# Value products of two dilated heads issued together, each head in its own half of the array's columns

### What does this kernel compute?

```python
def dilated_mixture(q, k, v):
    outs, lses = [], []
    for g, (window, dil) in enumerate(DIL_PATTERNS):          # 3 groups
        sl = slice(g * 4, (g + 1) * 4)                        # 4 heads of width 64
        o, l = dilated_group(q[:, :, sl], k[:, :, sl], v[:, :, sl], dil, window // (2 * dil))
        outs.append(o)
        lses.append(l)
    o = jnp.stack(outs, axis=0)
    wts = jax.nn.softmax(jnp.stack(lses, axis=0), axis=0)
    return jnp.sum(o * wts[..., None], axis=0).reshape(B, T, 256)

# in the mixer
merged = sigmoid(ga) * (ya @ w_pa) + sigmoid(gb) * (yb @ w_pb) + sigmoid(gc) * (yc @ w_pc)
```

### What was edited?

The steps `pv` of branch C go from one for each of four head indices to one for each of two pairs of head indices. The two heads of a pair write the two halves of the bank's partitions, and their matmuls alternate in the order of issue. The timeline has the pairs after the second `turn` of each. `probT` gets two more tiles, in unused columns of `zone_q1`, so that the transposed probabilities of two head indices are held at once. ScalarE copies out one tile of 128 partitions for each pair in place of two of 64 partitions. The counts in the semaphore waits follow.

```diff
-        GATE0: [("turn", "C", 0)], GATE0 + 1: [("pv", "C", 0), ("score", "C", 1), ("soft", "C", 1)],
-        GATE0 + 2: [("turn", "C", 1)], GATE0 + 3: [("pv", "C", 1), ("score", "C", 2), ("soft", "C", 2)],
-        GATE0 + 4: [("turn", "C", 2)], GATE0 + 5: [("pv", "C", 2), ("score", "C", 3), ("soft", "C", 3)],
-        GATE0 + 6: [("turn", "C", 3)], GATE0 + 7: [("pv", "C", 3)],
+        GATE0: [("turn", "C", 0)], GATE0 + 1: [("score", "C", 1), ("soft", "C", 1)],
+        GATE0 + 2: [("turn", "C", 1)], GATE0 + 3: [("pv", "C", 0), ("score", "C", 2), ("soft", "C", 2)],
+        GATE0 + 4: [("turn", "C", 2)], GATE0 + 5: [("score", "C", 3), ("soft", "C", 3)],
+        GATE0 + 6: [("turn", "C", 3)], GATE0 + 7: [("pv", "C", 1)],
...
-        probT = zone_t[:, :].rearrange("p (s k t) -> p s k t", s=4, k=TT)
+        probT = [z.rearrange("p (k t) -> p k t", k=TT)
+                 for z in [zone_t[:, i * 512:i * 512 + 512] for i in range(4)]
+                 + [zone_q1[:, (6 + 2 * i) * T:(8 + 2 * i) * T] for i in range(2)]]
...
-                        sp.wait_ge(S["pv_pe"], l * 12 + 12)
+                        sp.wait_ge(S["pv_pe"], l * 10 + 10)
...
-                            pe.wait_ge(S["turn_v"], l * N_TURN + turn_no("C", n, 2) + 1)
+                            pe.wait_ge(S["turn_v"], l * N_TURN + turn_no("C", 2 * n + 1, 2) + 1)
...
-                            m = n % 2
                             for g in range(C_GROUPS):
-                                hd = g * C_HEADS + n
                                 for kt in range(TT):
-                                    last = pe.matmul(o[m * DH:m * DH + DH, 0:T], v_of["C"][:, kt, hd * DH:hd * DH + DH],
-                                                     probT[:, g, kt, :], start=(g == 0 and kt == 0),
-                                                     stop=(g == C_GROUPS - 1 and kt == TT - 1))
+                                    for m in range(2):
+                                        hd = g * C_HEADS + 2 * n + m
+                                        last = pe.matmul(o[m * DH:m * DH + DH, 0:T], v_of["C"][:, kt, hd * DH:hd * DH + DH],
+                                                         probT[3 * m + g][:, kt, :], start=(g == 0 and kt == 0),
+                                                         stop=(g == C_GROUPS - 1 and kt == TT - 1))
...
-                            m = n % 2
-                            nc.scalar.activation(y_of["C"][m * DH:m * DH + DH, n // 2, :], bank[7][m * DH:m * DH + DH, 0:T],
-                                                 ACT.Copy).then_inc(S["y_s"], 1)
+                            nc.scalar.activation(y_of["C"][:, n, :], bank[7][:, 0:T], ACT.Copy).then_inc(S["y_s"], 1)
...
-                            s = part if br == "C" else n % 4
+                            s = 3 * (n % 2) + part if br == "C" else n % 4
...
-                                dve.wait_ge(S["pv_pe"], l * 12 + 8 + n)
+                                dve.wait_ge(S["pv_pe"], l * 10 + 8 + n // 2)
```

More of the change, by code:

```diff
@@ L791, in _ @@
                             if n > 0:
-                                pe.wait_ge(S["y_s"], l * 8 + n)
+                                pe.wait_ge(S["y_s"], l * 6 + n)
                             for kt in range(TT):
@@ L796, in _ @@
                                     last = pe.matmul(o[m * DH:m * DH + DH, 0:T], v_of["A"][:, kt, hd * DH:hd * DH + DH],
-                                                     probT[:, hd % 4, kt, :], start=(kt == 0), stop=(kt == TT - 1))
+                                                     probT[hd % 4][:, kt, :], start=(kt == 0), stop=(kt == TT - 1))
                         elif br == "B":
@@ L801, in _ @@
                             if n == 0:
-                                pe.wait_ge(S["y_s"], l * 8 + 4)
+                                pe.wait_ge(S["y_s"], l * 6 + 4)
                                 pe.wait_ge(S["unit_s"], l * N_UNITS + 12)
@@ L806, in _ @@
                             for kt in range(TT):
-                                last = pe.matmul(o[:, 0:T], v_of["B"][:, kt, n * P:n * P + P], probT[:, n % 4, kt, :],
+                                last = pe.matmul(o[:, 0:T], v_of["B"][:, kt, n * P:n * P + P], probT[n % 4][:, kt, :],
                                                  start=(kt == 0), stop=(kt == TT - 1))
@@ L814, in _ @@
                             else:
-                                pe.wait_ge(S["y_s"], l * 8 + 4 + n)
-                            m = n % 2
+                                pe.wait_ge(S["y_s"], l * 6 + 4 + n)
                             for g in range(C_GROUPS):
-                                hd = g * C_HEADS + n
                                 for kt in range(TT):
-                                    last = pe.matmul(o[m * DH:m * DH + DH, 0:T], v_of["C"][:, kt, hd * DH:hd * DH + DH],
-                                                     probT[:, g, kt, :], start=(g == 0 and kt == 0),
-                                                     stop=(g == C_GROUPS - 1 and kt == TT - 1))
+                                    for m in range(2):
[3 more added lines that the diff above has]
+                                                         stop=(g == C_GROUPS - 1 and kt == TT - 1))
                         last.then_inc(S["pv_pe"], 1)
@@ L841, in _ @@
                         if n == 8:
-                            pe.wait_ge(S["y_s"], l * 8 + 8)
+                            pe.wait_ge(S["y_s"], l * 6 + 6)
                         if n > 0:
@@ L1154, in _ @@
                     elif kind == "pv":
-                        act.wait_ge(S["pv_pe"], l * 12 + pv_no(br, n) + 1)
+                        act.wait_ge(S["pv_pe"], l * 10 + pv_no(br, n) + 1)
                         if br == "A":
@@ L1404, in _ @@
                             o = {"A": bank[4 + n % 2], "B": bank[5], "C": bank[5 + part % 2]}[br]
-                            s = part if br == "C" else n % 4
+                            s = 3 * (n % 2) + part if br == "C" else n % 4
                             dve.wait_ge(S["turn_pe"], l * N_TURN + no + 1)
                             if br == "A" and n >= 4:
-                                dve.wait_ge(S["pv_pe"], l * 12 + (n - 4) // 2 + 1)
+                                dve.wait_ge(S["pv_pe"], l * 10 + (n - 4) // 2 + 1)
                             elif br == "B":
-                                dve.wait_ge(S["pv_pe"], l * 12 + 4)
+                                dve.wait_ge(S["pv_pe"], l * 10 + 4)
                             elif br == "C":
-                                dve.wait_ge(S["pv_pe"], l * 12 + 8 + n)
-                            V.tensor_copy(probT[:, s, :, :].rearrange("p k t -> p (k t)"), o[:, :]).then_inc(S["turn_v"], 1)
+                                dve.wait_ge(S["pv_pe"], l * 10 + 8 + n // 2)
+                            V.tensor_copy(probT[s].rearrange("p k t -> p (k t)"), o[:, :]).then_inc(S["turn_v"], 1)
                     elif kind == "inv":
```

### What does the profiler show before the change?

One profiled execution on the slowest core, in us unless ns is written; L12 is line 12 of the kernel. 1 busy time (PEld: TensorE's weight loads), 2 busy tenths in 40 slices (PEclk: granted clock), 3 DMA queues, 4 the chain that ended last, 5 costly groups with the idle time before them and its releaser, 6 DMA issues.

```text
span 1224.3 us, 18454 instructions
## 1 busy us (share of the span) xinstructions
PE 1157.6 (95%) x6844; PEld 800.6 (65%) x6844; DVE 561.1 (46%) x1008; ACT 365.0 (30%) x669; POOL 80.2 (7%) x72
## 2 busy tenths in 40 slices
PE   4999999999979999999979999999999799999996
PEld 4988888889964444444459888888889744444443
DVE  3487865543553222222255878664534442222223
ACT  4455543323431111111044545523324411111111
POOL 2131110010000000000013211100000000000000
PEclk9999999999989999999989999999999899999999
DMA  9793432326669699999567533322156776999991
GB/s 312 211 303 138 138 138 69 104 79 238 269 274 381 236 410 422 424 426 424 212 233 221 185 138 127 133 85 104 69 217 263 311 312 260 406 426 427 424 425 47
DMA packets 82427, 306.77 MB, mean 251 GB/s; under 512 B 22608, under 2 KB 32912, under 8 KB 69168
## 3 DMA queue, kind: packets, MB, share of 16 engines
q1 hardware_dynamic: 81072, 303.37, 64.2%
q0 software_dynamic: 992, 1.35, 0.6%
q10 hardware_dynamic: 288, 1.05, 0.2%
HBM read 305.33 MB, written 2.95 MB: 252 GB/s over the span
## 4 chain that ended last, share of the span: by engine, by line
PE 83%; DVE 6%; issue 4%; SPq 3%; DMA 2%; ACT 2%; DVEq 0%; ACTq 0%
PE bank L702 25%; PE bank L945 18%; PE bank L976 9%; PE bank L914 6%; PE bank L848 6%; PE bank L993 3%; PE bank L869 3%; SPq L459 2%; PE bank L764 2%; PE bank L820 2%; DMA copies<-in_na_rpb 1%; PE bank L785 1%; PE bank L874 1%; PE bank L950 1%; PE bank L715 1%
## 5 line engine op out<-in xcount | busy, mean ns | idle before, releaser
L1287 DVE TENSOR_TENSOR w_lo<-ring,w_hi 128x1024 fp32r<-128x1024 f32 x148 | 183.7, 1257 | 181.9 <-ACT w_hi L1054 180.8
L702 PE MATMUL bank<-xn_hi,w_hi 128*128 128x256 f32 x832 | 210.9, 291 | 5.7 <-DVE xn_lo L1307 5.7
L945 PE MATMUL bank<-ring,zone_p 128*64 128x512 f32 x928 | 209.4, 594 | 2.1 <-DVE zone_p L1533 2.1
L1054 ACT ACTIVATE w_hi<-ring 128x1024 fp32r<-128x1024 f32 x148 | 154.2, 1057 | 182.5 <-PE bank L702 157.2
L702 PE MATMUL bank<-xn_lo,w_hi 128*128 128x256 f32 x832 | 205.6, 284 | 0.0
L702 PEld LDWEIGHTS bank<-xn_hi,w_hi 128*128 128x128 f32 x832 | 160.4, 193 | 13.9 <-issue 6.8
L702 PEld LDWEIGHTS bank<-xn_lo,w_hi 128*128 128x128 f32 x832 | 160.7, 193 | 0.2
L945 PEld LDWEIGHTS bank<-ring,zone_p 128*64 128x64 f32 x928 | 69.3, 137 | 129.7 <-issue 129.7
L702 PE MATMUL bank<-xn_hi,w_lo 128*128 128x256 f32 x832 | 116.8, 283 | 0.0
L976 PE MATMUL bank<-ring,zone_t 128*64 128x512 f32 x512 | 113.4, 595 | 0.0
L702 PEld LDWEIGHTS bank<-xn_hi,w_lo 128*128 128x128 f32 x832 | 107.5, 192 | 0.0
(11 more groups left out here) (214 smaller groups left out, 1472.4 us busy)
## 6 DMA issues: line engine op xcount, KB each, us to landing
ring<-in_w SPq DMA_DIRECT2D x90, 2048.0 KB, 12.4
ring<-in_w_in SPq DMA_DIRECT2D x32, 2048.0 KB, 8.6
early<-in_w SPq DMA_DIRECT2D x6, 2048.0 KB, 10.1
ring<-in_w_o SPq DMA_DIRECT2D x8, 1024.0 KB, 8.4
ring<-in_w SPq DMA_DIRECT2D x6, 1024.0 KB, 6.8
ring<-in_w_pa SPq DMA_DIRECT2D x2, 2048.0 KB, 7.4
ring<-in_w_pb SPq DMA_DIRECT2D x2, 2048.0 KB, 7.5
zone_b<-copies SPq DMA_DIRECT2D x48, 64.0 KB, 2.7
```

What stands on the lines that cost most here:

```text
L702: last = pe.matmul(o, lhs, rhs, start=(first and k == ks[0] and w is w_h and x_ is xn_hi3), stop=(done and low == 1 and k == ks[-1]))
L945: last = pe.matmul(o[i * CAP:i * CAP + CAP, :], xgT[:, k, i * CAP:i * CAP + CAP], w[i][:, k, :], start=(k == 0), stop=(k == KD - 1))
L1054: nc.scalar.activation(part_of(w_hi, n, half), weights_of(n, half), ACT.Copy).then_inc(S["hi_s"], 1)
L1287: V.tensor_tensor(part_of(w_lo, n, half), weights_of(n, half), part_of(w_hi, n, half).bitcast(F32), ALU.subtract).then_inc(S["lo_v"], 1)
```

### What were the times without the change?

| | before |
|---|---|
| time, median of 3 runs | 1226.23 us (1224.14 to 1227.42) |
| time of the profiled execution | 1226.01 us |
| span of the profiled execution | 1224.3 us |
| mean granted TensorE clock | 0.985 |
| TensorE matmul busy | 1157.6 us (95%) |
| VectorE busy | 561.1 us (46%) |
| ScalarE busy | 365.0 us (30%) |
| DMA, mean over the span | 251 GB/s |
| share of TensorE in the chain that ended last | 83% |

### Faster or slower?

New time over old: 0.9911, so faster.

| | before | after |
|---|---|---|
| time, median | 1226.14 us (1224.14 to 1227.42, 4 runs) | 1215.07 us (1214.28 to 1215.79, 4 runs) |
| ratio to before | | 0.9911, 95% interval 0.9894 to 0.9928 |
| time and span of the profiled execution | 1226.01, 1224.3 us | 1214.28, 1212.6 us |
| mean granted TensorE clock | 0.985 | 0.982 |
| TensorE matmul busy | 1157.6 us | 1146.2 us |

The kernel became 11.07 us faster, and TensorE is busy 11.4 us less with the same 6844 records. In the changed kernel the C value product is L822, the branch projection L850, the mask of the C scores L760, the C scores L766, the transposes L787.

A forecast was written before the change was run, and what follows sets the result against it. The prediction took TensorE to bound the gate units. A gain of 2.45 to 2.75 us per pair, two pairs in each of two layers, gave 9.8 to 11 us off and a forecast of 1215.5 us, range 1212 to 1221 us.

The forecast's parts named there:

- TensorE bounds the gate units: Gate units: TensorE runs one step after the other, and C value products, 2.73 us each, are on the chain that ended last.
- Two halves run side by side: C value products: two heads in separate column halves overlap, as in the A branch, where 8 records take 1.01 us.
- the lower of the two prices: Pair of C heads, 24 records: nearer 2.75 us if part of the A branch's 1.01 us is start-up paid once.
- The price of 3.03 us: Pair of C heads: cost of its 24 records at the A branch's pace of 0.126 us each.
- The gain of a pair: C value products: two heads cost 5.48 us before, so pairing them saves 2.45 to 2.75 us for each pair.
- the total of 9.8 to 11 us: Whole kernel: the gain of 2.45 to 2.75 us for each pair, with two pairs in each of two layers.
- The softmax keeps its cover: Next head's softmax: unit and branch work before the transposes stays untouched by the removed product; nothing else on TensorE's path grows.
- The early expert loads move forward with TensorE: Early expert loads: they wait for the last value product, ending some 5 us earlier per layer, and don't eat the gain.
- The way to the other side: C pairs: no overlap, exposed weight loads, some 3 us added per pair, 12 us in all; slower by over 0.3%: chance 0.02.

### Why was the prediction right?

The main cause of the 11.07 us is that the second head of each pair runs wholly beside the first, in the other half of the array's columns, on the engine that sets the end, so that two products of 2.74 us in each layer go. A pair of heads takes 2.74 us on TensorE, as one head did before, and without the second head's products the step still took 2.73 us and the kernel 1215.23 us against 1215.07 us. With both heads put in the same half, their order of issue and place kept, the step took 5.33 us and the kernel 1226.93 us, the time of before (1226.07 us).

- **TensorE bounds the gate units, and the C products lie on the chain that ended last.** So it was: the SyncE issues that wait for the last C product came 5.65 us earlier relative to the start of the gate units in the first layer and 5.66 us in the second, 11.31 us together, and the median fell by 11.07 us (8.8 to 13.0 us by the interval of the ratio).
- **Two halves run side by side, read from the A branch, where 8 such records took 1.01 us.** So it was, and the lower of the two prices given for a pair of C heads (24 records) held: it took 2.74 us, against 3.03 us if every 8 records cost what they did in the A branch, and 2.75 us if a group's start is paid once. The records of one half start every 0.216 us. Beyond these slots a group pays about 0.15 us: 2.74 us are 12 slots and 0.15 us, and the 1.01 us of the A branch are 4 slots and 0.15 us. The price of 3.03 us counted the 0.15 us three times.
- **The gain of a pair, put at 2.45 to 2.75 us, was mis-sized a little.** It is 2.84 us. The sum took off the product alone and left out that the branch projection ahead of it, with all 128 columns, is followed 0.10 us sooner when no product of 64 columns comes next (3.45 us against 3.55 us). That is 0.4 us over the four removed steps, and the total of 9.8 to 11 us should have been some 11.3 us. That the forecast of 1215.5 us still lies 0.4 us from the median is in part luck, as single executions of one kernel differ by up to 3.3 us.
- **The softmax keeps its cover.** From the C scores to the transposes that need their softmax it is 12.10 us in both kernels (206.82 to 218.92 before, 203.74 to 215.84 after), and the probabilities are scaled well ahead, at 212.8 after. Removing the product in front of the scores moved both ends alike.
- **The early expert loads move forward with TensorE.** They did (287.56 to 281.67, and 902.56 to 892.35), and the expert stage behind them kept its pace on TensorE: 234.62 us of matmul work in 238 us in the first layer, before and after.
- **The way to the other side, no overlap and weight loads exposed, for some 1238 us.** Nothing of it was seen. Even without any overlap, with both heads in one half, the records kept their pitch of 0.216 us and the time came back to that of before.

The Trainium skill's page "TensorEngine Tiling (Array Packing)", section "Key Properties", says that tiles of the array work independently and can run weight loads and matmuls in parallel. The trace agrees: 24 records of two half-width tiles in 2.74 us, 12 of one in 2.73 us. The same section says that a change of the tiling mode drains the engine. The traces fit that with the 0.10 us ahead of each group of half-width matmuls, and with 0.10 us of the 0.15 us beyond its slots: the pair's last record starts at 229.77 and the next step, with all 128 columns, 0.31 us later in place of 0.216 us. No run here separated a drain from other costs of starting or ending a group.

### What carries over to other kernels?

The float32 matmuls here whose stationary tile has 64 columns left half of TensorE's array unused, as a second head beside the first took no more time (2.74 us against 2.73 us). So look for a second one of the same shape that can be held back until both are ready, and put the two in different halves of the output partitions. The price is buffers for what waits (here two tiles of 512 elements on each partition), and here it paid in full because TensorE sets the end and no work of TensorE waited for the delayed first head. The matmuls of the two halves need not alternate one by one: in runs of two matmuls of each head the kernel took 1214.83 us, against 1215.07 us. Issued one head after the other, six matmuls ahead of six, it took 1222.84 us; lengths in between were not tried.

### What did the runs show of the hardware that was not expected?

The two halves of the array's columns do not keep to the common order of issue. With four records of one head issued ahead of four of the other, the records still started in turn, 0.06 us apart, and the step took 2.79 us; with twelve ahead of twelve, the second head's first four records started beside the first head's last four, and the step took 4.52 us, 0.80 us less than the 5.32 us of two heads in one half. Were every matmul (two records) to start no sooner than the one issued ahead of it, each run of four could share only its first two slots with the last two of the run before; six runs would need 4 + 5 x 2 = 14 slots of 0.216 us, with the 0.15 us that a group pays beyond its slots 3.17 us.

The Trainium skill's page "TensorE: Matmul & The Clock Gate", section "The mechanism", says that matmuls start and end strictly in program order. For the two column halves here the traces differ from it, by the 2.79 us against 3.17 us and by the starting times; there the measurement decides. Where twelve records could have gone ahead, four did; what sets this depth was not tried.
